# Gate and up of twenty feed-forward tiles a layer as seven block products

**Profile.** How to read it: one execution, slowest core, us unless ns; L and a number is a source line. 1 busy time by engine, 2 the same in 40 slices (tenths; PEclk the granted TensorE clock), 3 DMA queues, 4 the chain that set the end, 5 groups by cost and what they waited for, 6 DMA issues and landing times. The chain is left out here.

```text
span 2107.4 us, 46663 instructions
## 1 busy us (share of the span) xinstructions
PE 2007.5 (95%) x20636; PEld 1886.0 (89%) x20636; DVE 1144.0 (54%) x1578; ACT 544.6 (26%) x1012; POOL 205.2 (10%) x291
## 2 busy tenths in 40 slices
PE   8998999998999999999999878879999999999998
PEld 7997779996999999997988867668998899999997
DVE  5336886454656555336557734337654565555433
ACT  2005874113210110001237433334212211010111
POOL 5000001000200000110000345410010100000000
PEclk9999999999999999999999999999999999999999
DMA  4234212351323323332222000023351232333222
GB/s 133 82 123 143 61 32 81 121 164 57 90 81 90 90 85 101 95 85 57 70 71 61 8 4 4 4 72 102 103 168 41 61 90 81 88 90 88 83 83 79
DMA packets 299361, 169.77 MB, mean 81 GB/s; under 512 B 10328, under 2 KB 294176, under 8 KB 299200
## 3 DMA queue, kind: packets, MB, share of 16 engines
q1 hardware_dynamic: 294976, 151.25, 25.0%
q10 hardware_dynamic: 4224, 16.12, 2.0%
HBM read 155.94 MB, written 11.41 MB: 79 GB/s over the span
## 5 line engine op out<-in xcount | busy, mean ns | idle before, releaser
L259 PE MATMUL psum<-words_r,weights_high_r 128*128 128x272 f32 (+1 forms) x7808 | 1320.0, 290 | 7.4 <-PEq L179 3.7
L259 PEld LDWEIGHTS psum<-words_r,weights_high_r 128*128 128x128 f32 x7808 | 1117.0, 189 | 19.4 <-issue 15.1
L259 PE MATMUL psum<-words_r,weight_ring_r 128*128 128x272 f32 (+1 forms) x3904 | 829.3, 289 | 0.0
L259 PEld LDWEIGHTS psum<-words_r,weight_ring_r 128*128 128x128 f32 x3904 | 620.2, 190 | 0.0
L205 DVE TENSOR_SCALAR weights_high_r<-weight_ring 128x1024 fp32r<-128x1024 f32 (+1 forms) x258 | 177.9, 690 | 517.2 <-PE psum L259 513.2
L210 DVE TENSOR_TENSOR weight_ring_r<-weight_ring,weights_high_r 128x1024 fp32r<-128x1024 f32 (+1 forms) x264 | 319.4, 1210 | 11.2 <-ACT weights_high_r L350 2.3
L2045 ACT ACTIVATE words<-words 128x544 f32<-128x544 f32 x44 | 29.1, 660 | 448.3 <-DVE words L1963 448.3
L405 POOL TENSOR_TENSOR words<-words,words 128x544 f32<-128x544 f32 x35 | 61.6, 1760 | 766.0 <-ACT words L392 766.0
L2806 PE MATMUL psum<-words 64*64 64x64 f32 (+1 forms) x3168 | 90.8, 236 | 20.7 <-issue 17.5
L2806 PEld LDWEIGHTS psum<-words 64*64 64x64 f32 x3168 | 71.4, 135 | 34.9 <-issue 31.5
L210 DVE TENSOR_TENSOR words_r<-words,words_r 128x544 fp32r<-128x544 f32 (+5 forms) x124 | 87.7, 720 | 7.9 <-ACT words_r L337 2.6
(11 more groups left out here) (346 smaller groups left out, 1947.7 us busy)
## 6 DMA issues: line engine op xcount, KB each, us to landing
weight_ring<-in_ffn_w_gate_up_dram SPq DMA_DIRECT2D x88, 512.0 KB, 3.9
weight_ring<-in_xa_w_kv_dram SPq DMA_DIRECT2D x32, 512.0 KB, 3.9
weight_ring<-in_ffn_w_down_dram SPq DMA_DIRECT2D x32, 448.0 KB, 3.6
weight_ring<-in_sb_w_qkv_dram SPq DMA_DIRECT2D x24, 512.0 KB, 3.8
weight_ring<-in_xa_w_q_dram SPq DMA_DIRECT2D x16, 512.0 KB, 4.0
weight_ring<-in_xa_w_o_dram SPq DMA_DIRECT2D x16, 512.0 KB, 3.8
weight_ring<-in_ffn_w_down_dram SPq DMA_DIRECT2D x16, 512.0 KB, 3.9
weight_ring<-in_sb_w_o_dram SPq DMA_DIRECT2D x8, 512.0 KB, 3.9
```

The source lines that it names most:

```text
L259: last = nc.tensor.matmul(c.psum[0:job.m(u), job.bank(q) + h, 0:w], weights[:, k, :], x[:, k, h * w:(h + 1) * w], start=job.opens(u) and k ...
```

**Old kernel.**

- median of 3 runs: 2107.98 us (2106.9 to 2118.1)
- profiled execution: 2109.09 us, span 2107.4 us
- TensorE busy: 2007.5 us, 95%
- VectorE busy: 1144.0 us, 54%
- ScalarE busy: 544.6 us, 26%
- GpSimd busy: 205.2 us, 10%
- mean granted clock of TensorE: 0.986

**Computes.**

```python
def swiglu_ffn(h, w_gate_up, w_down):        # h 544 x 1024, w_gate_up 1024 x 5632, w_down 2816 x 1024
    gate, up = jnp.split(h @ w_gate_up, 2, axis=-1)
    return (jax.nn.silu(gate) * up) @ w_down
...
    h = rms_norm(x, p['norm_ffn'][layer])
    x = x + swiglu_ffn(h, p['ffn_w_gate_up'][layer], p['ffn_w_down'][layer])
```

**Change tried.** For tiles 2 to 21 of each layer the gate and up tiles are taken together as a 2 x 2 block matrix (gate or up by the two halves of the 1024 inputs), and the input as one of two halves of features by two halves of tokens. Seven products of blocks (a11, s1, s2, a12, s3, s4, a22), combined by sums, stand in place of eight; each is 4 blocks x 3 passes = 12 matmuls of 272 tokens. VectorE makes three sums of the weights (s1, s3, s2) and GpSimd the fourth (s4); four sums of the input (t1 to t4) are made once a layer. High parts of the weights are now made by ScalarE, low parts by VectorE. ScalarE copies three intermediate results out of PSUM (snapshots), and VectorE adds them. The split of the hidden tiles moves behind the last tile, and the loops are unrolled. The down product waits for it by hidden tiles 8, 15 and 22, as before.

```diff
@@ class Core, class SevenProducts @@
+class SevenProducts:
+    FIRST = 2
+    T_ORDER = ("t1", "t2", "t3", "t4")
+    X = {"a11": "b11", "a12": "b21", "s4": "b22", "a22": "t4", "s1": "t1", "s2": "t2", "s3": "t3"}
+    PLACE = {"a11": (0, 0), "a12": (0, 4), "s3": (1, 0), "a22": (1, 4)}
+    def __init__(self, c, name, x, gain, high, low, up, hidden, gated, norm, whole):
...
+        self.sum_at = {"s1": [8 * q] * 2, "s2": [8 * q + w] * 2, "s4": [8 * q + 2 * w, 8 * q + 3 * w]}
+        self.highs = {"a11": c.high_r[:, 0, 0:4], "a12": c.high_r[:, 0, 4:8], "s3": c.high_r[:, 1, 0:4], "a22": c.high_r[:, 1, 4:8],
+                      "s1": c.sum_high[:, 0], "s2": c.sum_high[:, 1], "s4": c.sum_high[:, 2]}
...
+    def landed(self, n, i):
+        u = 2 * n + i
+        return self.c.weights_landed[u % RING], 16 * (self.up.base + u // RING + 1)
+    def done(self, s, n):
+        if s in ("a12", "a22"):
+            u = 2 * n + (s == "a22")
+            return self.c.unit_done[u % RING], self.up.base + u // RING + 1
+        return self.multiplied[s], n - self.FIRST + 1
...
+    def token_difference(self, dve):
+        dve.wait_ge(*out_of(self.c, self.norm.job, KT - 1))
+        self.c.nc.vector.tensor_tensor(self.t_full["t1"], self.x[:, 0:4, HALF:T], self.x[:, 0:4, 0:HALF], ALU.subtract).then_inc(self.apart, 1)
...
+    def x_less(self, dve, t, h, other, ready):
+        dve.wait_ge(ready, 4)
+        for k in range(4):
+            self.c.nc.vector.scalar_tensor_tensor(out=self.t_full[t][:, k, :], in0=self.x[:, 4 + k, h * HALF:(h + 1) * HALF],
+                                                  scalar=self.gain[:, 4 + k:5 + k], in1=other[:, k, :],
+                                                  op0=ALU.mult, op1=ALU.subtract).then_inc(self.t_ready[t], 1)
...
+    def sum(self, dve, s, n):
+        nc, k = self.c.nc, n - self.FIRST
+        a11, a21, a22 = (self.words(q, n) for q in ("a11", "s3", "a22"))
+        if s == "s1":
+            dve.wait_ge(*self.landed(n, 1))
+            if k:
+                dve.wait_ge(*self.done("s1", n - 1))
+            nc.vector.tensor_tensor(self.words("s1", n), a21, a22, ALU.add).then_inc(self.summed["s1"], 1)
+        elif s == "s3":
+            dve.wait_ge(*self.landed(n, 0))
+            dve.wait_ge(self.summed["s1"], k + 1)
+            nc.vector.tensor_tensor(a21, a11, a21, ALU.subtract).then_inc(self.summed["s3"], 1)
+        else:
+            if k:
+                dve.wait_ge(*self.done("s2", n - 1))
+            nc.vector.tensor_tensor(self.words("s2", n), self.words("s1", n), a11, ALU.subtract).then_inc(self.summed["s2"], 1)
+    def last_sum(self, pool, n):
+        k = n - self.FIRST
+        pool.wait_ge(*self.landed(n, 0))
+        pool.wait_ge(self.summed["s2"], k + 1)
+        if k >= 2:
+            pool.wait_ge(*self.done("s4", n - 2))
+        self.c.nc.gpsimd.tensor_tensor(self.words("s4", n), self.words("a12", n), self.words("s2", n), ALU.subtract).then_inc(self.summed["s4"], 1)
+    def take_high(self, act, s, n):
+        if s in ("a11", "a12"):
+            act.wait_ge(*self.landed(n, 0))
+        elif s == "a22":
+            act.wait_ge(*self.landed(n, 1))
+        else:
+            act.wait_ge(self.summed[s], n - self.FIRST + 1)
+        if n > self.FIRST:
+            act.wait_ge(*self.done(s, n - 1))
+        elif s in ("a11", "a12"):
+            act.wait_ge(*done(self.c, self.up, 2))
+        elif s in ("s3", "a22"):
+            act.wait_ge(*done(self.c, self.up, 3))
+        self.c.nc.scalar.activation(self.highs[s], self.words(s, n), ACT.Copy).then_inc(self.high_taken[s], 1)
+    def take_low(self, dve, s, n):
+        dve.wait_ge(self.high_taken[s], n - self.FIRST + 1)
+        if s in ("s1", "a11"):
+            dve.wait_ge(self.summed["s2"], n - self.FIRST + 1)
+            dve.wait_ge(self.summed["s3"], n - self.FIRST + 1)
+        elif s in ("s2", "a12"):
+            dve.wait_ge(self.summed["s4"], n - self.FIRST + 1)
+        take_low(self.c, self.words(s, n, F32R), self.words(s, n), self.highs[s]).then_inc(self.low_taken[s], 1)
+    def multiply(self, pe, s, n):
+        nc, k, x = self.c.nc, n - self.FIRST, self.X[s]
+        pe.wait_ge(self.low_taken[s], k + 1)
+        if k == 0 and x in self.T_ORDER:
+            pe.wait_ge(self.t_low, self.T_ORDER.index(x) + 1)
+        if s == "a11" and k < 2:
+            pe.wait_ge(*out_of(self.c, self.up, k))
+        if s == "a11" and k >= 2:
+            pe.wait_ge(self.added["c21"], k - 1)
+        if s == "s1" and k >= 2:
+            pe.wait_ge(self.added["c12"], k - 1)
+        if s == "s2":
+            pe.wait_ge(self.snapped[0], k + 1)
+        if s == "a12" and k == 0:
+            pe.wait_ge(*out_of(self.c, self.up, 2))
+        if s == "a12" and k:
+            pe.wait_ge(self.added["c11"], k)
+        if s == "s3":
+            pe.wait_ge(self.snapped[1], k + 1)
+        if s == "a22":
+            pe.wait_ge(self.snapped[2], k + 1)
+        if s == "s4":
+            pe.wait_ge(self.added["c22"], k + 1)
+        low, high = self.words(s, n, F32R), self.highs[s]
+        x_high, x_low = self.x_parts[x]
+        opens = s in ("a11", "s1", "a12")
+        for j in range(4):
+            for i, (w, v) in enumerate(((high, x_high), (high, x_low), (low, x_high))):
+                last = nc.tensor.matmul(self.psum(s, n), w[:, j, :], v[:, j, :], start=opens and j == 0 and i == 0,
+                                        stop=j == 3 and i == 2, skip_group_check=True)
+        last.then_inc(self.done(s, n)[0], 1)
+    def snapshot(self, act, i, n):
+        s, reader = (("a11", "c11"), ("s2", "c12"), ("s3", "c22"))[i]
+        act.wait_ge(*self.done(s, n))
+        if n >= self.FIRST + 2:
+            act.wait_ge(self.added[reader], n - self.FIRST - 1)
+        self.c.nc.scalar.activation(self.snap[i][n % 2], self.psum(s, n), ACT.Copy).then_inc(self.snapped[i], 1)
+    def gate_half(self, dve, s, n):
+        i, product, h = {"c11": (0, "a12", 0), "c12": (1, "s4", 1)}[s]
+        dve.wait_ge(*self.done(product, n))
+        dve.wait_ge(self.snapped[i], n - self.FIRST + 1)
+        dve.wait_ge(self.whole, n - 1)
+        self.c.nc.vector.tensor_tensor(self.gated[:, n % 2, h * HALF:(h + 1) * HALF], self.psum(product, n), self.snap[i][n % 2],
+                                       ALU.add).then_inc(self.added[s], 1)
...
+    def up_second(self, dve, n):
+        dve.wait_ge(*self.done("s1", n))
+        dve.wait_ge(self.snapped[2], n - self.FIRST + 1)
+        self.c.nc.vector.tensor_tensor(self.hidden.full[:, n, HALF:T], self.psum("s1", n), self.snap[2][n % 2], ALU.add).then_inc(self.added["c22"], 1)
+    def up_first(self, dve, n):
+        dve.wait_ge(*self.done("a22", n))
+        self.c.nc.vector.tensor_tensor(self.hidden.full[:, n, 0:HALF], self.psum("a22", n), self.norm.inv[:, 0:HALF],
+                                       ALU.mult).then_inc(self.added["c21"], 1)
...
@@ feed_forward @@
+    def hidden_high(act, n):
+        act.wait_ge(multiplied, n + 1)
+        act.wait_ge(*seven.done(("s1", "s2", "s3", "a22", "s4", "s4")[n // 4], last_tile))
+        nc.scalar.activation(hidden.high[:, n, :], hidden.full[:, n, :], ACT.Copy).then_inc(high, 1)
+    def hidden_low(dve, n):
+        dve.wait_ge(high, n + 1)
+        take_low(c, hidden.low[:, n, :], hidden.full[:, n, :], hidden.high[:, n, :]).then_inc(low, 1)
...
-            with pe.Fori(1, up.iters) as it:
-                for u in range(RING):
-                    multiply_unit(c, pe, up, it, u)
+            for n in range(first, FT):
+                for s in ("a11", "s1", "s2", "a12", "s3"):
+                    seven.multiply(pe, s, n)
+                if n > first:
+                    seven.multiply(pe, "s4", n - 1)
+                seven.multiply(pe, "a22", n)
+            seven.multiply(pe, "s4", last_tile)
+            for it in range(down.iters):
+                for u in range(down.per):
+                    if it == 0 and u == 0:
+                        pe.wait_ge(seven.added["c21"], FT - first - 1)
+                        pe.wait_ge(seven.added["c12"], FT - first - 1)
...
+            for n in range(first, FT):
+                seven.last_sum(pool, n)
...
+            silu(act, 0)
+            for t in ("t1", "t2", "t3", "t4"):
+                seven.take_t_high(act, t)
+            for s in ("a11", "s1", "s2", "a12"):
+                seven.take_high(act, s, first)
+            silu(act, 1)
+            seven.take_high(act, "s3", first)
+            for n in range(first, FT):
+                seven.snapshot(act, 0, n)
+                if n - 2 >= first:
+                    silu(act, n - 2)
+                seven.take_high(act, "a22", n)
+                seven.snapshot(act, 1, n)
+                seven.take_high(act, "s4", n)
+                if n < last_tile:
+                    seven.take_high(act, "a11", n + 1)
+                else:
+                    for j in range(4):
+                        hidden_high(act, j)
```

(230 more changed lines are left out.)

2 lines of the change are left out of this document (1 added, 1 removed).

**Forecast.** TensorE, full before, would wait each tile on a chain behind s4 through ScalarE and VectorE: 11.7 us a tile saves 12 us, the layers' ends lose 28 us, about 2124 us; predicted 2122 us, range 2082 to 2150.

**Effect.** The kernel now needs 2.3% more time.

The kernel takes 2160.51 us, the median of 2154.06 to 2163.46, against 2110.02 us before: a ratio of 1.0229 (95% interval 1.0191 to 1.0267), so 50 us slower; the interval reaches below 1.02, so slower is clear and "by 2% or more" is not. The profiled execution took 2159.21 us, its span 2157.4 us.

A forecast was written before the change was run, and what follows sets the result against it.

The forecast's parts named there:

- The price of a tile: Feed-forward loop: 12.0 us before, 11.7 us after the change, a saving of 0.3 us a tile, 12 us in all.
- the ends of the layers: Start and end of each layer: VectorE falls behind, TensorE waits 4 us and some 10 us; 28 us in two layers.
- my sum: Whole kernel: 28 us lost at the ends against 12 us saved in the tiles, 16 us more, about 2124 us.
- just a22: End of a tile: after s4 of the tile before, only a22 (1.5 us) is left for TensorE ahead of the next tile.
- The chain that I named: Behind s4: ScalarE's copy 0.60 us, VectorE's two low parts 0.69 us each; next tile 2.2 us after s4, 11.2 us a tile.
- The 0.2 us of semaphores: Hand-offs between engines in the chain from s4 to the next tile: an estimated 0.2 us.
- GpSimd's hold on VectorE: VectorE's passes beside GpSimd's sum, which waits for the same s4, run longer: another 0.5 us a tile on the chain.

**Why the prediction was wrong.**

The direction was right, slower, but not the size: I gave 2122 us, 2150 at most, and it took 2160.5 us, 38 us more. The price of a tile makes 31 us of that; the ends of the layers 3 us, and the rest is that the kernel before took 2110.0 us beside it (my sum began at 2108.0) and that I gave 2122 where my sum said 2124.

**The main cause of the outcome** is the order of ScalarE's list. The product a22 adds into the PSUM bank of s3, so it waits until ScalarE has copied s3 out. That copy stands behind the high parts of s4 and of the next a11, and the first of these waits until TensorE is done with s4 of the tile before. So a22 starts 1.68 us late in nearly every tile, and over both layers the waits for this copy are 68.1 us, more than the 60 us of matmuls saved. With the copy put ahead of the two high parts, one line moved, the kernel took 2141.6 us in place of 2160.5: 19 us, not 68, as the next wait comes up behind the first. With the parts of the next a11 moved ahead of those of s4 as well, in ScalarE's and VectorE's lists, it took 2114.2 us. That is level with the kernel before and no gain: a tile is then 11.23 us and not 10.5, which takes 29 of the 60 us, and the ends of the layers, below, take the rest.

**The failed step** was the price of a tile. I said that when s4 of one tile ends "just a22" is left ahead of the next tile, and let a22 run while ScalarE and VectorE made the next parts: 9.0 us for six products and 2.7 us of copies, 11.7 us a tile, 12 us saved in all. But a22 isn't free to run. A tile takes 12.48 us (12.0 before), so the loop loses some 0.48 us in each of 40 tiles, 19 us, instead of winning 12: 31 us off. I followed the buffer that s4's high part waits for, and not what else stands behind that wait in the same list.

**The chain that I named** (the high part of s4 on ScalarE, then the low parts of s4 and of the next a11 on VectorE, then the next tile) exists, as the second in line. With the copy first, TensorE waited for the low part of the next a11, the tile took 11.98 us, and the first matmul of a11 started 2.6 us after ScalarE began the high part of s4. My 11.7 us left out that a TensorE that stops also loses busy time: 546 matmuls of the changed kernel's loop counted 69.95 us, 0.128 us each against 0.125 us in the kernel before, where it never stops: about 0.3 us a tile. The 0.2 us of semaphores in the same sum was an estimate that no row of before shows; in the trace with the copy first the three hand-offs are 0.09 us (TensorE to ScalarE), 0.04 us (ScalarE to VectorE) and 0.06 us (VectorE to TensorE), 0.19 us together.

**GpSimd's hold on VectorE** was right in size and wrong in place. A low part takes 1.23 us beside GpSimd's sum and 0.69 us without, as the 0.5 us that I put down. (I had given no working from a pass of 1.89 us, beside one of 0.73 us, to 0.5 us, so the size owes something to luck.) But with the sum moved to VectorE and nothing else changed the kernel took 2162.4 us, no less than 2160.5: the late a22 hides it. It also gave VectorE the sum to make, so the times price the hold net of that. Only with the copy out of the way did it count (2141.6 us against 2124.8 us).

**The ends of the layers**: I took 28 us in all, 4 us at the start and 10 us ahead of the down product in each layer. The measured loss of 50 us less the loop's 19 leaves 31 us there. So the total was near, partly by luck, for its parts differ. The waits came out a little smaller: 3.60 us ahead of the first product in both layers; in the first layer 3.34, 3.59 and 3.96 us ahead of the last a22 and of the first and the second down unit; in the second layer 3.34 us and three down units with 4.1 us together. Beyond what a tile of the loop waits anyway that is some 22 us. The granted clock, which I put at nothing without a reason, adds to it: behind five of these waits it fell to 0.50, and by an estimate from the trace (the matmuls there, against 0.125 us each) these stretches cost 1.6 to 2.6 us each, some 10 us. The two estimates make 32 us of the 31; no run tested them apart. With 14 of 22 low parts of hidden tiles left out at the end, on the kernel of 2114.2 us, it took 2110.3 us: what holds the first down unit is the work ahead of the eighth low part.

**What to carry to other kernels.**

When an instruction in an engine's list waits for a late event, price everything behind it in that list, also what was ready long before: here TensorE's waits for a 0.4 us copy, ready one product early, came to 68.1 us, more than the matmuls saved. Where products share a PSUM bank, the copy between them is on TensorE's path, so look at what stands ahead of it in its engine's list; moving it ahead won 19 us here, and the two lists' order around it 46 us in all. A removed contention shows no gain while another wait covers it; test it again after the longer wait is gone (moving GpSimd's sum won nothing first, 17 us then).

**What the runs showed of the hardware.**

ScalarE's list ran strictly in order, at a cost that can be seen: it was idle for 4.19 us, and in the last 1.5 us of them, one product, a copy that TensorE needed was ready, but the instruction ahead of it waited.

Behind a wait of 3.60 us the granted clock fell to 0.50 when TensorE started again, and 60 matmuls took 9.3 us; with constant matmuls in the wait it stayed at 1.00 and they took 7.5 us. In the loop, waits of 1.68 us left it at 1.00. The length of the one wait doesn't decide alone: in the kernel as changed, 3.34 us ahead of the last a22 left the clock at 1.00 in the first layer and was followed by a fall to 0.50 in the second. Stretches behind these two waits, which ended at 849.43 and 1996.98 us (granted clock third from the end, a mean over the stretch):

```profile
850.00:852.00 2.00, 2.00 (x18) 2.00 (x17) 1.97 (x4) 1.48 (x3) 0.00 (x0) 1.00 0.00 0
...
1995.00:2000.00 5.00, 3.02 (x17) 3.05 (x18) 4.96 (x9) 4.03 (x8) 0.00 (x0) 0.80 0.00 0
```

Constant 128 x 128 float32 matmuls took 0.229 us each, against 0.125 us for one of 272 columns in the split format, and left two records each in the trace: 26 left 52. Those of the split format left one each: the 480 that the change saves are 480 records less (20636 before, 20156 after).
